# Three-branch attention layer on eight cores: branch ends read the accumulator banks directly, the ranking steps move behind the transposes, and one values buffer gets its heads innermost

## The edit

The end of a branch no longer copies banks 4 and 5 into a buffer EV: maximum, reciprocal and the final product read the banks, and the first "pv" of the next branch waits for the final product instead of the copies. LAG goes from 6 to 5 with a longer list of first lags, "fin" stands one unit after the last "pv", and the output sums stay three units behind it. The ranking steps stand later in the chain (behind the second group's "c_tr" and "c_eT"), whose scale goes from 35 to 37 units. VF and VPs hold the 65 columns outside and the 8 heads inside, so that the weights are read with a dense inner axis, the projection's copy writes, and the "pv" matmul reads, every eighth element.

```diff
@@ -144,12 +144,12 @@
 GROUP_STEPS = ((0, "c_qk", 0), (1, "c_qk", 1), (2, "c_exp", 0), (3, "c_exp", 1), (5, "c_sum"), (6, "c_acc", 0), (7, "c_acc", 1),
                (8.5, "c_tr"), (10, "c_eT"), (12, "c_pv"), (13.5, "c_on"))
 SECOND_GROUP = 14
-RANKING = ((22.5, "c_imp"), (25.5, "c_top", 0), (27, "c_top", 1), (31.5, "c_pn"), (33, "c_pno"))
-CHAIN_UNITS = 35
-
-
-LAG = 6
-FIRST_LAGS = (8, 8, 7, 7)
+RANKING = ((25, "c_imp"), (28, "c_top", 0), (29.5, "c_top", 1), (33.5, "c_pn"), (35, "c_pno"))
+CHAIN_UNITS = 37
+
+
+LAG = 5
+FIRST_LAGS = (8, 8, 7, 7, 6, 6)
 
 
 def chain_steps(g):
@@ -238,9 +238,9 @@
             lag = FIRST_LAGS[ti] if ti < len(FIRST_LAGS) else LAG
             later(lag, ("pv", g, ph, j, ti))
             if ti == len(tiles) - 1:
-                later(lag, ("fin", g, ph))
+                later(lag + 1, ("fin", g, ph))
                 if ph != "fox":
-                    later(lag + 3, ("sum", g, ph))
+                    later(lag + 4, ("sum", g, ph))
             yield from ready(("pm", "vp"))
             yield from advance(chain)
             yield from ready(("pv", "fin", "sum", "o_out"))
@@ -336,7 +336,7 @@
     ONE_AP = A0.get([1], F32)
     misc_end = A0.cur
     KF = A0.get([4, 4096], BF16)
-    VF = A0.get([32, 8, 65], BF16)
+    VF = A0.get([32, 65, 8], BF16)
     kf_end = A0.cur
     KS0 = A0.get([4096], BF16)
     KS1 = A0.get([4096], BF16)
@@ -415,8 +415,7 @@
     QA = [AE.get([8, 128], BF16) for _ in range(2)]
     wgt = AE.get([32, 8], F32)
     wgb = AE.get([32, 8], BF16)
-    VPs = [AE.get([8, 65], BF16) for _ in range(8)]
-    EV = AE.get([8, 65], F32)
+    VPs = [AE.get([65, 8], BF16) for _ in range(8)]
     rl = AE.get([8], F32)
     coef = AE.get([8], F32)
     coefc = AE.get([8], F32)
@@ -538,7 +537,7 @@
     v_init, a_hT, a_vso, a_fmD = sig("v_init"), sig("a_hT"), sig("a_vso"), sig("a_fmD")
     d_nlf, c_peb, c_peW, c_kco, c_vco = sig("d_nlf"), sig("c_peb"), sig("c_peW"), sig("c_kco"), sig("c_vco")
     t_tbl, t_bao = sig("t_tbl"), sig("t_bao")
-    e_go, e_wg, e_vpD, e_pmD, e_ev, e_fin = sig("e_go"), sig("e_wg"), sig("e_vpD"), sig("e_pmD"), sig("e_ev"), sig("e_fin")
+    e_go, e_wg, e_vpD, e_pmD, e_fin = sig("e_go"), sig("e_wg"), sig("e_vpD"), sig("e_pmD"), sig("e_fin")
     k_acc, k_top, k_eT, k_on, k_pno, o_out = sig("k_acc"), sig("k_top"), sig("k_eT"), sig("k_on"), sig("k_pno"), sig("o_out")
     f_t, g_x1, g_hT, g_at, h_x1, h_o = sig("f_t"), sig("g_x1"), sig("g_hT"), sig("g_at"), sig("h_x1"), sig("h_o")
 
@@ -782,7 +781,7 @@
                     e.wait_ge(*e_pv.at((g, "fox", j - 8)))
                 elif g != SEQ[0]:
                     e.wait_ge(*e_pv.at((earlier(g), "fox", 2 * earlier(g) + 1)))
-                wv = wgb[:, j, :].rearrange("p (h o) -> p h o", o=1).broadcast_to([128, 8, 65])
+                wv = wgb[:, j, :].rearrange("p (o h) -> p o h", o=1).broadcast_to([128, 65, 8])
                 e.tensor_tensor(VPs[j % 8], VF[:, j, :, :], wv, ALU.mult).then_inc(*e_vpP.up((g, j)))
             elif kind == "pm":
                 u = s[1:4]
@@ -846,7 +845,7 @@
                 if tt == 0:
                     norm_act(e, j + 3)
                 e.wait_ge(*a_vf.at(j))
-                e.activation(VF[:, j, :, 0:64], bank(4 * (j % 2))[:, 0:512].rearrange("p (h d) -> p h d", h=8), AF.Copy).then_inc(*a_vfo.up(j))
+                e.activation(VF[:, j, 0:64, :].rearrange("p d h -> p h d"), bank(4 * (j % 2))[:, 0:512].rearrange("p (h d) -> p h d", h=8), AF.Copy).then_inc(*a_vfo.up(j))
             if stl == 7:
 
                 e.wait_ge(*d_nlf.at())
@@ -1167,9 +1166,9 @@
                 if ph == "fox":
                     e.wait_ge(*vp_done(g, j))
                 for h in range(8):
-                    if ti == 0 and h % 4 == 0 and (g, ph) != (SEQ[0], "fox"):
-                        e.wait_ge(*e_ev.at((*branch_before(g, ph), h // 4)))
-                    V = VPs[j % 8][:, h, :] if ph == "fox" else (VW if ph == "win" else VS)[:, j, h // 4, :]
+                    if ti == 0 and h == 0 and (g, ph) != (SEQ[0], "fox"):
+                        e.wait_ge(*e_fin.at(branch_before(g, ph)))
+                    V = VPs[j % 8][:, :, h] if ph == "fox" else (VW if ph == "win" else VS)[:, j, h // 4, :]
                     c = (FOX_COL if ph == "fox" else NSA_COL)[h]
                     i_ = mm(e, bank(4 + h // 4)[:, (h % 4) * 65:(h % 4) * 65 + 65], Pt[:, c:c + 128], V, ti == 0 and h % 4 == 0, False)
                 i_.then_inc(*e_pv.up(u))
@@ -1344,7 +1343,7 @@
         v.memset(tbld[32:33, :], -BIG)
         v.wait_ge(*ld_t.at("ohc"))
         v.tensor_tensor(tbld[0:32, :], tblf[0:32, :], t31r[0:32, :], ALU.subtract).then_inc(*t_tbl.up())
-        v.memset(VF[:, :, :, 64:65], 1.0)
+        v.memset(VF[:, :, 64:65, :], 1.0)
         v.memset(VS[:, :, :, 64:65], 1.0)
         v.memset(VW[:, :, :, 64:65], 1.0)
         v.memset(VCA[:, :, :, :], 0.0)
@@ -1475,27 +1474,26 @@
                     v.tensor_tensor(P3, P3, EBS[:, j - 2 * g + 1, :, :], ALU.mult).then_inc(*e_pmD.up(u))
             elif kind == "fin":
                 ph = s[2]
+                acc = pairs[2].rearrange("p (b c) -> p b c", b=2)[:, :, 0:260].rearrange("p b (h d) -> p b h d", h=4)
                 v.wait_ge(*e_pv.at((g, ph, 2 * g + 1)))
                 if (g, ph) != (SEQ[0], "fox"):
                     v.wait_ge(*e_fin.at(branch_before(g, ph)))
-                for n in range(2):
-                    v.tensor_copy(EV[:, n * 4:n * 4 + 4, :], bank(4 + n)[:, 0:260].rearrange("p (h d) -> p h d", h=4)).then_inc(*e_ev.up((g, ph, n)))
-                v.wait_ge(*e_ev.at((g, ph, 1)))
-                v.tensor_scalar(rl, EV[:, :, 64], 1e-30, None, ALU.max).then_inc(*v_step.up(("r", g, ph)))
+                v.tensor_scalar(rl.rearrange("p (b h) -> p b h", b=2), acc[:, :, :, 64], 1e-30, None, ALU.max).then_inc(*v_step.up(("r", g, ph)))
                 v.wait_ge(*v_step.at(("r", g, ph)))
                 v.reciprocal(rl, rl).then_inc(*v_step.up(("rr", g, ph)))
                 v.wait_ge(*v_step.at(("rr", g, ph)))
                 if ph == "fox":
                     if earlier(g, 2) is not None:
                         v.wait_ge(*o_tr.at(earlier(g, 2)))
-                    v.tensor_tensor(ofb[buf(g)], EV[:, :, 0:64], rl.rearrange("p (h o) -> p h o", o=1).broadcast_to([128, 8, 64]), ALU.mult).then_inc(*e_fin.up((g, ph)))
+                    v.tensor_tensor(ofb[buf(g)].rearrange("p (b h) d -> p b h d", b=2), acc[:, :, :, 0:64],
+                                    rl.rearrange("p (b h o) -> p b h o", b=2, o=1).broadcast_to([128, 2, 4, 64]), ALU.mult).then_inc(*e_fin.up((g, ph)))
                 else:
                     v.tensor_tensor(coef, rl, sig3[:, :, 1 if ph == "slc" else 2], ALU.mult).then_inc(*v_step.up(("co", g, ph)))
                     v.wait_ge(*v_step.at(("co", g, ph)))
                     if g != SEQ[0]:
                         v.wait_ge(*o_nb.at(earlier(g)))
-                    v.tensor_tensor(ons if ph == "slc" else onw, EV[:, :, 0:64], coef.rearrange("p (h o) -> p h o", o=1).broadcast_to([128, 8, 64]),
-                                    ALU.mult).then_inc(*e_fin.up((g, ph)))
+                    v.tensor_tensor((ons if ph == "slc" else onw).rearrange("p (b h) d -> p b h d", b=2), acc[:, :, :, 0:64],
+                                    coef.rearrange("p (b h o) -> p b h o", b=2, o=1).broadcast_to([128, 2, 4, 64]), ALU.mult).then_inc(*e_fin.up((g, ph)))
             elif kind == "c_sum":
                 grp = s[2]
                 v.wait_ge(*k_ex.at((g, grp, 3)))
```

## The program it belongs to

```python
def fox_attention(q, k, v, f_logit, b_f):          # 8 heads of 64, 4096 positions
    c = jnp.cumsum(jax.nn.log_sigmoid(f_logit + b_f), axis=1)   # per head
    s = q @ k * SCALE + c[query] - c[key]
    return masked_softmax(s, key <= query) @ v

def nsa_attention(...):                            # 8 heads, keys and values in 2 groups
    ...
        p_cmp = masked_softmax(s + bias, cmp_end <= qpos)       # up to 255 compressed keys
        o_cmp = p_cmp @ vc
        imp = jnp.einsum('bgrqc,cs->bgqs', p_cmp, overlap)      # importance of 64-key blocks
        _, sel = lax.top_k(where(forced, 1e4, where(valid, imp, -1)), 16)
        o_slc = softmax over the keys of the 16 selected blocks @ v
        o_win = softmax over the last 512 keys @ v
    return sum over branches of sigmoid(gate_logit) * (o_cmp, o_slc, o_win)

h = rms_norm(x, g_attn)
... = split(h @ w_in)
merged = sigmoid(g_a) * (o_fox @ w_br_fox) + sigmoid(g_b) * (o_nsa @ w_br_nsa)
x = x + merged @ w_out
x = x + square(relu(rms_norm(x, g_mlp) @ w_ff1)) @ w_ff2
return rms_norm(x, g_final)
```

## Where the time went without the edit

| | us |
|---|---|
| median of 3 runs | 1922.61 (1919.2 to 1924.14) |
| profiled execution | 1926.02 |
| its span, slowest core | 1924.5 (cores 1899.2 to 1924.5) |
| TensorE busy | 1636.9 (85%) |
| ScalarE busy | 977.0 (51%) |
| VectorE busy | 892.7 (46%) |
| GpSimd busy | 464.3 (24%) |

### Profiler output for the unedited kernel

One profiled execution on the slowest core, in us unless ns is written; L12 is line 12 of the kernel. 1 busy time (PEld: TensorE's weight loads), 2 busy tenths in 40 slices (PEclk: granted clock), 3 DMA queues, 4 the chain that ended last, 5 costly groups with the idle time before them and its releaser, 6 DMA issues.

```text
span 1924.5 us, 41127 instructions; the slowest of 8 cores (1899.2 to 1924.5 us)
## 1 busy us (share of the span) xinstructions
PE 1636.9 (85%) x14652; PEld 922.0 (48%) x14652; DVE 892.7 (46%) x1582; ACT 977.0 (51%) x1542; POOL 464.3 (24%) x456
## 2 busy tenths in 40 slices
PE   6799998677777787878677878899999999999897
PEld 3456655544444554555445544344444444344343
DVE  1335444365766767585657574233242151340422
ACT  3345452376876786979687878233232041230321
POOL 3100003144443443463534352122200000000000
PEclk9899999787878887989797979899999999999898
DMA  9933328623232211303031314711047357254343
GB/s 178 185 110 95 99 88 114 108 41 41 48 46 47 47 29 30 73 20 72 20 56 31 73 42 132 214 56 33 1 150 223 98 151 232 104 165 169 110 153 110
DMA packets 149032, 182.65 MB, mean 95 GB/s; under 512 B 59545, under 2 KB 115617, under 8 KB 147395
## 3 DMA queue, kind: packets, MB, share of 16 engines
q1 hardware_dynamic: 129940, 130.46, 22.5%
q0 software_dynamic: 18896, 49.56, 15.5%
HBM read 195.40 MB, written 50.89 MB: 128 GB/s over the span
## 4 chain that ended last, share of the span: by engine, by line
PE 65%; ACT 12%; issue 9%; DVE 9%; DMA 3%; SPq 1%; DVEq 0%; ACTq 0%; POOL 0%; POOLq 0%
PE pair L997 63%; ACT arena L909 10%; ACT arena L922 2%; DVE arena L1463 1%; DMA arena<-xf 1%; DMA out<-arena 1%; DVE arena L1518 1%; PE pair L1006 1%; DVE arena L1482 1%; DMA arena<-ohc 1%; DVE arena L1515 1%; DVE arena L1472 1%; SPq L670 1%; DVE arena L1552 0%; DVE arena L1475 0%
## 5 line engine op out<-in xcount | busy, mean ns | idle before, releaser
L997 PE MATMUL pair<-arena 128*128 128x65 bf16 (+10 forms) x13936 | 1600.2, 278 | 240.6 <-ACT arena L909 78.8
L997 PEld LDWEIGHTS pair<-arena 128*128 128x128 bf16 (+2 forms) x13936 | 874.4, 103 | 937.9 <-issue 411.8
L909 ACT ACTIVATE arena<-pair 128x1024 bf16<-128x1024 f32 x634 | 619.4, 1032 | 184.5 <-PE pair L997 178.5
L943 ACT ACTIVATE arena<-pair 128x512 f32<-128x512 f32 x128 | 76.0, 597 | 312.0 <-PE pair L997 308.4
L786 POOL TENSOR_TENSOR arena<-arena 128x520 bf16<-128x520 bf16 x136 | 160.8, 1196 | 52.1 <-PE pair L997 51.5
L1630 DVE SCALAR_TENSOR_TENSOR arena<-pair,arena 128x512 bf16<-128x512 f32 x128 | 88.0, 690 | 119.4 <-ACT arena L943 119.4
L1463 DVE TENSOR_TENSOR arena<-arena 128x520 bf16<-128x520 bf16 x136 | 125.3, 933 | 9.3 <-PE pair L997 7.5
L795 POOL TENSOR_TENSOR arena<-arena 128x512 bf16<-128x512 bf16 x90 | 112.8, 1283 | 66.1 <-ACT arena L909 66.1
L1600 DVE TENSOR_TENSOR arena<-pair,arena 128x512 f32<-128x512 f32 x32 | 20.6, 686 | 199.8 <-PE pair L997 199.8
L816 POOL TENSOR_SCALAR arena<-arena 128x1024 bf16<-128x1024 f32 x16 | 17.9, 1118 | 299.8 <-ACT arena L962 299.8
L1472 DVE TENSOR_TENSOR arena<-arena 128x512 bf16<-128x512 bf16 x90 | 72.0, 837 | 14.8 <-ACT arena L909 14.0
(11 more groups left out here) (141 smaller groups left out, 953.0 us busy)
## 6 DMA issues: line engine op xcount, KB each, us to landing
arena<-wf_bf SPq DMA_DIRECT2D x256, 128.0 KB, 2.9
arena<-wf_bf SPq DMA_DIRECT2D x128, 256.0 KB, 3.9
arena<-xf SPq DMA_DIRECT2D x32, 512.0 KB, 4.9
wf_bf<-wf POOLq DMA_DIRECT2D x32, 512.0 KB, 8.6
arena<-xo SPq DMA_DIRECT2D x16, 512.0 KB, 4.8
out<-arena SPq DMA_DIRECT2D x16, 512.0 KB, 2.8
h_own<-arena POOLq DMA_DIRECT2D x8, 512.0 KB, 6.0
q_own<-arena POOLq DMA_DIRECT2D x8, 512.0 KB, 3.1
```

The costliest lines, as they stand in the source:

```text
L909: e.activation(Pts[n % 9], scores(u)[:, :], AF.Exp, scale=SCALE).then_inc(*e_ex.up(u))
L943: e.activation(sqr[n % 2], bank(2 + ffc % 4)[:, 0:512], AF.Square).then_inc(*g_sq.up(n))
L997: return e.matmul(o, lhsT, rhs, start=first, stop=last, skip_group_check=True)
```

## Forecast, written ahead of the run

ScalarE's and TensorE's own work was taken as the floor, only TensorE's waits for VectorE as winnable: 15 + 8 + 3 = 26 us, less about 2 for the clock, giving 1898 us, 8 times in 10 between 1872 and 1945 us.

## On the chip

Run time went up by 5.9%.

| | us |
|---|---|
| after, median | 2036.18 |
| before, median beside it | 1923.38 |
| ratio after / before | 1.059, 95% interval 1.0569 to 1.0611 |
| span of the profiled execution, slowest core | 2034.2 (before 1924.5) |
| granted clock of the cores, mean | 0.834 to 0.845 (before 0.913 to 0.925) |

The kernel became 5.9% slower, some 113 us. This ratio and those of the experiments leave out disturbed executions, and the kernel with only the read made dense is told by the two undisturbed ones that it had.

A forecast was written before the change was run, and what follows sets the result against it.

The forecast's parts named there:

- The strided read as the unlikely side: TensorE reading forgetting values every eighth element: if products doubled, 120 us added, about 2017 us; slower by over 0.3%: 0.24.
- The price of a product: TensorE's 65-column products: 55 ns each, beside a weight load that may hide a slower read; doubling 2176 adds 120 us.
- The clock: Granted clock in the attention stage: falls as idling goes, taking about 2 us off the gain.
- The shorter values product: VectorE's 520-element values product with dense inner axes: some 400 ns instead of 933, relieving VectorE by about 70 us.
- The ranking behind the copy: TensorE's 24.7 us of waits for the copy of the turned scores: 15 us go once the ranking stands behind it.
- The branch ends: Between branches: banks come free later, but one more unit lies between; the 11.8 us of waits lose 3 at best.
- The waits for the output copy: TensorE's 13.5 + 9.5 us of waits at the output copy: a shorter VectorE queue takes off 8 us.

## Looking back

### Why the prediction was wrong

The main cause: TensorE reads the forgetting branch's values, its moving operand, 16 bytes apart, and a 65-column matmul then takes 118 ns instead of 33 ns at the full clock or 54 ns at half of it. With nothing but that read made dense again (the heads mixed and the forgetting weights set to 1, every instruction of the same size) the kernel took 1861 to 1863 us instead of 2036.18 us. So the read costs 174 us, and the rest of the change gives back some 60 us of it. With the true values and the old layout the changed kernel took 1870.72 us, so it is not the altered data that makes it fast.

The traces show how the 174 us come about. The table adds up the time from each matmul's start to the next one's, less TensorE's idle time between them, over the attention stage (first to last value matmul) of the slowest core of each kernel.

| us | before | after | after, read made dense |
|---|---|---|---|
| stage | 820.3 | 927.6 | 757.7 |
| 2176 forgetting value matmuls | 119.6 | 273.9 | 111.0 |
| the other value matmuls | 129.4 | 127.0 | 124.9 |
| all other matmuls, scores above all | 379.4 | 442.8 | 372.1 |
| TensorE idle | 191.8 | 83.8 | 149.6 |
| granted clock | 0.85 | 0.68 | 0.88 |

Between the last two columns the strided matmuls take 163 us more, the scores and the rest, which are the same instructions, 71 us more at the lower clock, and 66 us less idling hides a part of both. That the read's own 163 us come so near to the whole 174 us is chance: the loss by the clock and the idle time that was there to be filled nearly cancel.

Point by point:

- **The strided read as the unlikely side.** The forecast was 1898 us, and the strided read stood in it as the strongest way to the other side, with 2017 us and a chance of slower of 0.24. This is the step that failed. Nothing in the trace of before bore on it, as that kernel has no forgetting product with a strided operand; that its weight load might hide a slower read was a hope, and it was wrong.
- **The price of a product.** The forecast took 55 ns for a dense one, from busy time over count (190.2 us / 3456), and let it double to 110 ns, which adds 120 us. The 55 ns were right as a mean over both levels of the clock (33 ns from start to start at the full clock, 54 ns at half, and the step to the next row): the forgetting ones took 119.6 us, 55.0 ns each. With the strided read they took 125.9 ns each, 2.3 times as much and 154 us more. The weight load beside each hides little, since dense products already follow each other at 29 to 33 ns with a load for each.
- **The clock.** The forecast took off 2 us for a clock that falls as idling goes. It went from 0.84 and 0.86 in the two halves of the attention stage to 0.68 and 0.69, and it fell although TensorE idled less. From 400 to 1200 us the changed kernel had 7749 matmuls at 0.69, the kernel with only the read made dense 8994 at 0.89. So here the fall follows from the slow read. It did not make the strided products longer (118 ns at both levels), but the matmuls between them, 442.8 us instead of 372.1 us. A kernel that read dense values, but held TensorE up with slow values products, had 6758 matmuls at 0.72, and there the same matmuls took 433.1 us: they grow without strided neighbours, and the low clock is what the two kernels share. The Trainium skill says in "TensorE: Matmul & The Clock Gate", Part 1, that "the default state is throttled, and activity releases the throttle". These kernels agree in part: the clock was low in the two that got fewer matmuls through, but it also stood at 0.50 in a forgetting stretch of the changed kernel in which the profile has TensorE busy 30 of 30 us.
- **The shorter values product.** The forecast was about 400 ns instead of 933 ns, and some 70 us less work for VectorE. It was 518 ns by the mean and 56 us. The single product came out as forecast, 422 ns by the median instead of 693 ns; longer ones, up to 1.5 us, raise the mean. They are found beside GpSimd's work: with the read made dense, 60 products with no GpSimd instruction beside them took 421 ns by the median, and 76 with one took 820 ns. But the shorter product bought nothing that the runs show: with the old layout (989 ns a product) the rest of the change took 1870.72 us, ratio 0.9695 (0.9656 to 0.9734), and with the short product (660 ns) and a dense read 0.9671 (0.9604 to 0.9739).
- **The ranking behind the copy.** Forecast as a gain of 15 us. Alone it gave 1902.37 us, ratio 0.988 (0.9845 to 0.9916), about 23 us. The mechanism was right, and so was the size where the forecast had looked: from 560 to 1400 us TensorE's wait for the copy of the turned scores fell from 24.7 to 10.1 us. The forecast left out the start of the stage, where it fell from 18.1 to 12.9 us more; over the whole span it was 42.8 us and became 23.0 us. The wait for the output copy stayed (23.0 us, then 24.1 us).
- **The branch ends.** The forecast was a gain of 3 us at best, out of 11.8 us of waits. With the old layout and the rest of the change the waits for the two final products were 14.7 and 5.6 us, 20.3 in all: the banks do come free later, by more than the added unit gives. The waits for the output copy, of which 8 us were to go because VectorE's queue gets shorter, fell from 23.0 to 7.3 us. They did so with the old, long values product, and the ranking alone left them as they were, so the gain needs the lags or the branch ends. The kernel gained 3% without the layout. The part of that which the ranking doesn't explain, about 1.9% (0.9695 / 0.988), belongs to lags and branch ends together; which of them earns it was not tried.
- **The writing side.** ScalarE's copy of the projected values went from 599 to 2457 ns by its median, 32 times, about 59 us of work. It cost nothing that the time shows: the kernel with a dense read kept it and was among the fastest. From 100 to 300 us, in the projections, TensorE is busy 98% of the time with or without it.

So the forecast failed by one term. The gains forecast at 26 us were really about 60 us; the strided read, which stood outside the sum as a risk priced at 120 us, cost 174 us.

### What to carry to other kernels

Before a layout is turned for the sake of one engine, list every reader and writer of the buffer and price each: here VectorE saved 56 us off the critical path, and TensorE, whose products number eight to each of VectorE's or GpSimd's, paid 174 us on it. If a faster product is wanted all the same, stop at the smallest inner group that pays: four heads inside gave VectorE the same median of 422 ns as eight and TensorE a matmul of 61 to 62 ns, and took 1865.73 us, no measurable difference from the dense layout. Then hold the added time against the idle time that is there to take it: those matmuls took 40 us more in a stage with 158 us of idling, the strided ones 163 us more in one with 150 us, and only the second slowed the kernel and lowered its clock. Look at the distance of the matmuls' starts at each level of the clock: where it is the same at both, the array doesn't set it. And read a wait over the whole stage before it is priced: the stretch from 560 us on held 24.7 of 42.8 us.

### What the runs showed of the hardware

- A 65-column bf16 matmul whose moving operand lies 2, 8 or 16 bytes apart starts every 29 to 33, 62 or 117 ns at the full clock, and every 54 to 55, 61 or 118 ns at half. The 8-byte read costs nearly twice the dense one at the full clock and 7 ns at half. The Trainium skill's "SBUF — State Buffer", under Door 1, describes lines of 16 bytes in which consecutive accesses "hit full bandwidth (need ≥2 hits per line to absorb SRAM access latency)", and gives 8 bf16 elements as the stride that is still free. The 118 ns with one element in 16 bytes, a stride of 8, agree with the first in direction and not with the second; the 61 ns with two in 16 bytes are not full bandwidth; the measurement decides.
- ScalarE's copy of 128x512 values from PSUM took 599 ns (median) writing bf16 densely, 1331 ns writing 8 bytes apart and 2457 ns writing 16 bytes apart.
- VectorE's bf16 product of 128x520 elements took, by the median, 693 ns with one operand repeated along its inner axis, 422 ns with a dense inner axis of 8 heads or of 4, and 2476 ns when it wrote 130 bytes apart; GpSimd took 1078, 1055 (8 heads), 1067 (4 heads) and 2712 ns. Means lie higher and go with what runs beside: VectorE's 422 ns had means of 518 and 660 ns in two kernels that differ in TensorE's read and in the values of the weights.
- TensorE's clock stood at half for most of the time of the strided stretches although the engine was busy throughout (0.50 from 893 to 934 us, busy 41.0 of 41 us), and returned to 0.93 and above in the dense stretches beside them, where it was busy 82 to 84% of the time.
